# Value products of two head pairs in a row, and gates and output blocks reordered, in a two-layer sparse attention

**Profiler page.** One profiled execution on the slowest core, in us unless ns is written; L12 is line 12 of the kernel. 1 busy time (PEld: TensorE's weight loads), 2 busy tenths in 40 slices (PEclk: granted clock), 3 DMA queues, 4 the chain that ended last, 5 costly groups with the idle time before them and its releaser, 6 DMA issues.

```text
span 932.3 us, 16339 instructions
## 1 busy us (share of the span) xinstructions
PE 924.4 (99%) x6522; PEld 864.0 (93%) x6522; DVE 822.6 (88%) x1860; ACT 279.5 (30%) x629; POOL 7.2 (1%) x16
## 2 busy tenths in 40 slices
PE   9999999999999999999999999999999999999997
PEld 8889999999999988889999999999898888898886
DVE  5689999999999999969999999988899985899963
ACT  1042122212122012363132222220424563624561
POOL 0000000000000000000000000000000000000000
PEclk9999999999999999999999999999999999999999
DMA  9952666455554774756345454546952438442101
GB/s 354 402 228 69 227 217 213 178 207 195 212 185 155 242 276 124 282 222 254 119 167 204 181 221 186 200 160 211 386 191 99 155 96 288 149 162 101 33 1 45
DMA packets 38028, 177.12 MB, mean 190 GB/s; under 512 B 5168, under 2 KB 8768, under 8 KB 24512
## 3 DMA queue, kind: packets, MB, share of 16 engines
q1 hardware_dynamic: 35280, 170.00, 49.7%
q0 software_dynamic: 1152, 4.19, 2.1%
q10 hardware_dynamic: 1520, 1.89, 0.6%
HBM read 174.99 MB, written 2.65 MB: 191 GB/s over the span
## 4 chain that ended last, share of the span: by engine, by line
PE 91%; DVE 6%; DMA 1%; issue 1%; ACT 0%; DVEq 0%; POOL 0%; POOLq 0%
PE bank L1379 29%; PE bank L1451 15%; PE bank L1118 9%; PE bank L1538 6%; PE bank L1778 6%; PE bank L1764 3%; PE bank L1642 2%; PE bank L1661 2%; PE bank L1164 2%; PE bank L1584 1%; PE bank L1357 1%; PE bank L1183 1%; PE bank L1710 1%; PE bank L1190 1%; PE bank L1690 1%
## 5 line engine op out<-in xcount | busy, mean ns | idle before, releaser
L1451 PE MATMUL bank<-work,fring 128*128 128x128 f32 x1008 | 115.5, 275 | 0.0
L1451 PEld LDWEIGHTS bank<-work,fring 128*128 128x128 f32 x1008 | 114.0, 192 | 0.0
L2673 DVE SCALAR_TENSOR_TENSOR work<-work,cols 128x256 f32<-128x256 f32 x240 | 98.9, 482 | 1.0 <-ACT work L970 0.6
L1379 PE MATMUL bank<-sq,fring 128*128 128x128 f32 x640 | 84.2, 275 | 0.0
L776 ACT ACTIVATE work<-work,cols 128x256 f32<-128x256 f32 x88 | 48.1, 594 | 104.7 <-DVE work L2362 92.3
L1379 PE MATMUL bank<-ring,fring 128*128 128x128 f32 x640 | 78.0, 275 | 0.0
L1379 PE MATMUL bank<-sq,ring 128*128 128x128 f32 x640 | 78.0, 275 | 0.0
L1379 PEld LDWEIGHTS bank<-sq,fring 128*128 128x128 f32 x640 | 77.7, 192 | 0.0
L1379 PEld LDWEIGHTS bank<-ring,fring 128*128 128x128 f32 x640 | 74.7, 192 | 0.0
L1379 PEld LDWEIGHTS bank<-sq,ring 128*128 128x128 f32 x640 | 74.7, 192 | 0.0
L2375 DVE SCALAR_TENSOR_TENSOR work<-work,cols 128x256 f32<-128x256 f32 x176 | 71.5, 478 | 0.0
(11 more groups left out here) (454 smaller groups left out, 1749.8 us busy)
## 6 DMA issues: line engine op xcount, KB each, us to landing
ring<-in_ring SPq DMA_DIRECT2D x60, 1024.0 KB, 7.1
fring<-in_up SPq DMA_DIRECT2D x44, 1024.0 KB, 7.1
ada_w<-in_ada SPq DMA_DIRECT2D x48, 512.0 KB, 5.8
fring<-in_down SPq DMA_DIRECT2D x44, 512.0 KB, 4.8
fring<-in_ring POOLq DMA_DIRECT2D x4, 512.0 KB, 5.7
ring<-in_ring SPq DMA_DIRECT2D x2, 800.0 KB, 6.0
ring<-in_first SPq DMA_DIRECT2D x3, 512.0 KB, 6.0
bias_skewed<-bias_rows SPq DMA_DIRECT2D x1, 1536.0 KB, 17.5
```

The source lines that it names most:

```text
L1379: last = mm(bank[:, P * at:P * (at + 1)], w[:, k, P * c:P * (c + 1)], x[:, k, :], start=(k == 0), stop=(k == 3))
L1451: last = mm(bank[:, at + P * c:at + P * (c + 1)], w[:, P * c:P * (c + 1)], x, start=(i == 0 and at == 0 and c == 0), stop=(i == FF_STEPS - 1),
L2673: marks[c] = link(v.scalar_tensor_tensor(b_y[:, c, :], b_a[:, c, tap:tap + T], col("conv_w_2", 124 * l + 4 * tap + c), b_y[:, c, :], ALU.m ...
```

**Starting point.**

| what | before |
|---|---|
| median of 3 runs | 934.62 us (934.04 to 934.65) |
| profiled execution, its own time | 934.1 us |
| its span in the trace | 932.3 us |
| TensorE matmul busy | 924.4 us (99%) |
| TensorE weight load busy | 864.0 us (93%) |
| VectorE busy | 822.6 us (88%) |
| ScalarE busy | 279.5 us (30%) |
| granted TensorE clock | 0.999 |
| share of the chain that ended last | TensorE 91%, VectorE 6% |

**Task.**

```python
def second_block(x, c, ...):
    for l in range(DEPTH):                       # DEPTH = 2, 256 positions, width 1024
        ...
        y_conv = conformer_conv(u_val, u_gate, ...) * jax.nn.silu(g_conv)     # 512 channels, 31 taps
        y_attn = dsa_attention(c_q, c_kv, ...) * jax.nn.silu(g_attn)          # 8 heads x 64
        y = jnp.concatenate([y_conv, y_attn], axis=-1) @ w_out[l]
        x = x + gate[:, None, :] * rmsnorm_2(y, g_post[l])
# inside dsa_attention, for each head:
#   logits = q . kv + bias, masked to the selected keys
#   probs  = softmax(logits)
#   o      = (probs @ kv_selected) @ w_uv
```

**Patch.** The turned probabilities get four buffers in place of two; the two new ones lie in space that holds the indexer's queries earlier in the layer. The value products of pairs 0 and 1 are both made at `i = 5` (before: at 3 and 5), those of pairs 2 and 3 both at `i = 9` (before: at 7 and 9), and pair 2 goes to bank 1. VectorE's gate of pair 0 moves from head 4 to head 5, behind the taps; that of pair 2 moves behind the centring of the convolution branch. The output block `mix(1, 0, 4, 6)` moves ahead of the wait for the gate of pair 2.

```diff
         pt_sb = [sqf[:, DIAG * 4:DIAG * 5], nwt[:, 0:DIAG]]
+        pt_four = pt_sb + [W(4096 + DIAG * i, 4096 + DIAG * (i + 1)) for i in range(2)]
...
-        O_BANK = (4, 5, 4, 0)
+        O_BANK = (4, 5, 1, 0)
...
-                        nc.scalar.activation(pt_sb[(n - 1) % 2], pb[2 + (n - 1) % 2][:, 0:DIAG], ACT.Copy)\
+                        nc.scalar.activation(pt_four[(n - 1) % 4], pb[2 + (n - 1) % 2][:, 0:DIAG], ACT.Copy)\
...
-                    if i % 2 and i >= 3:
-                        pair = (i - 3) // 2
-                        pe.wait_ge(S("pt_out"), 8 * (1 + l) + 2 * pair + 2)
-                        if pair == 2:
-                            pe.wait_ge(S("y2_attn"), 4 * l + 1)
-                        if pair == 3:
-                            pe.wait_ge(S("max_done"), 8 * (1 + l) + 7)
-                        bank = pb[O_BANK[pair]]
-                        for b, lo in ((0, 0), (1, P)):
-                            for half in range(2):
-                                h = 2 * pair + half
-                                pt = pt_sb[half][:, 0:T] if b == 0 else pt_sb[half][:, T:DIAG]
-                                last = mm(bank[64 * half:64 * half + 64, lo:T], b_vals[:, b, 64 * h:64 * h + 64], pt,
-                                          start=(b == 0), stop=(b == 1), skip_group_check=True)
-                        last.then_inc(S("o_done"), 1)
+                    if i in (5, 9):
+                        pe.wait_ge(S("pt_out"), 8 * (1 + l) + i - 1)
+                        if i == 9:
+                            pe.wait_ge(S("max_done"), 8 * (1 + l) + 8)
+                        for pair in ((0, 1) if i == 5 else (2, 3)):
+                            bank = pb[O_BANK[pair]]
+                            for b, lo in ((0, 0), (1, P)):
+                                for half in range(2):
+                                    h = 2 * pair + half
+                                    pt = pt_four[h % 4][:, 0:T] if b == 0 else pt_four[h % 4][:, T:DIAG]
+                                    last = mm(bank[64 * half:64 * half + 64, lo:T], b_vals[:, b, 64 * h:64 * h + 64], pt,
+                                              start=(b == 0), stop=(b == 1), skip_group_check=True)
+                            last.then_inc(S("o_done"), 1)
...
+                mix(1, 0, 4, 6)
                 pe.wait_ge(S("y2_attn"), 4 * l + 3)
                 mix(0, 0, 6, 7)
                 mix(0, 1, 6, 7)
-                mix(1, 0, 4, 6)
                 ss(sums(l, VAR), pb[3][:, 0:T], b_ysq[:, 0, :])
...
                         taps((2, 3), 2)
-                        if n_head == 4:
-                            gate_attention(0)
                         reciprocals(n_head)
                     elif n_head == 5:
                         taps((2, 3), 2)
+                        gate_attention(0)
                         reciprocals(5)
...
-                gate_attention(2)
                 assert done_taps == [TAPS - 1] * CC
                 dve.wait_ge(S("ss_done"), sums_on_pe(l, MEAN))
...
                     .then_inc(S("yn_done"), 1)
+                gate_attention(2)
                 gate_attention(3)
```

**Forecast.** The prediction took TensorE to bound the layers' attention: 0.65 us of moved products less 0.23 us of earlier resumption, 0.4 us a layer, 0.8 us in all (0.5 with smaller slack elsewhere); forecast 935.2 us, range 933.8 to 936.5 us.

**Outcome.** New time over old: 1.0012, so close to no change.

| what | before | after |
|---|---|---|
| median, 22 runs each | 934.46 us | 935.49 us (934.80 to 936.53) |
| ratio, 95% interval | | 1.0012 (1.0007 to 1.0018) |
| profiled execution, its own time | 934.1 us | 935.33 us |
| its span in the trace | 932.3 us | 933.5 us |
| TensorE matmul busy | 924.4 us (99%) | 924.8 us (99%) |

The account below looks back on a forecast made before the run.

Parts of the forecast that it names:

- The joints: Value products on TensorE: each of two merges per layer saves one pair of joints, 0.23 us; 0.9 us in all without waits.
- The wait that takes it back: Before head 7's transposes: TensorE arrives 1.1 us earlier, then waits about 0.9 us for ScalarE's scaling.
- The size, where the forecast was low: Both attention layers: 0.4 us later per layer, 0.8 us in all; smaller slack elsewhere can make it 0.5.
- the 0.23 us by which VectorE's chain was to start earlier: VectorE before head 6: it waited 0.28 us for scores that come 0.23 us earlier, so its chain gains about 0.23 us.
- the prediction's own sum: TensorE, per layer: resumes 0.23 us earlier, still has 0.65 us of moved products to do, so 0.4 us later.
- The gates: Gates moved behind the centring fall into VectorE's idle time and release the output blocks in time, behind a 0.9 us block.
- The way to a clearly slower kernel: At the output blocks: late gates also hold TensorE by 0.6 us a layer, 936.7 us; chance of over 0.2% slower 0.13.
- The rival: At i = 5: two groups before head 6's scores idle VectorE 0.92 us, not 0.28, causing the loss; no chance given.

**Why the prediction was right, and which term was mis-sized.**

The main cause of the measured loss is that the value products of the third pair of heads were moved away from a place where they cost TensorE nothing, to one where they cost 0.65 us a layer. In the second layer, from the block ahead of the seventh head's transposes to the transposes of the eighth and last head, TensorE took 3.89 us with these products (889.15 to 893.04 us) and 3.89 us without them (889.73 to 893.62 us): waits took their place. With only the third and fourth pairs' products merged, the kernel lost 1.30 us in the stretch that holds both attention loops, all of the loss (the full change: 1.22 us; medians 935.49 us against 934.46 us, ratio 1.0012, interval 1.0007 to 1.0018). With only the first two pairs merged it lost nothing there (-0.08 us). The medians of these two runs were 935.56 and 934.41 us.

- **The joints.** The prediction held that each merge saves one pair of joints between 64-column and 128-column weights, 0.23 us, and so 0.46 us a layer if nobody waits. Up to the start of the next instruction, a single group costs TensorE 0.88 us with its joints, and the two groups in a row took 1.54 us (the sums before them start at 894.87 and need 0.43 us; the next block starts at 896.84). Two single ones take 1.76 us, so a merge saves 0.22 us. That term was right. The Trainium skill's page "TensorEngine Tiling (Array Packing)", section Key Properties, says that changing the tiling mode, and not merely the tile, drains TensorE. The traces agree in that no joint lies between two groups of the same shape: the second group starts 0.10 us after the first one's last product (885.99 and 886.09 us), about what a product of 128 columns takes.
- **The wait that takes it back.** The prediction held that TensorE, without the third pair's products, comes early to the transposes of the last head and waits there for the scaled probabilities. This was right. The reciprocal at 892.57 us, the scaling from 892.76 and the transposes at 893.62 follow one another at once. The wait only begins earlier than it said, one head before: TensorE loses 0.37 us before the transposes of the seventh head, 0.10 us behind them, for ScalarE's copy of gate products, and 0.44 us up to those of the last. When 0.86 us of other products per layer was put there, those transposes started at 893.63, 3.89 us behind the start of the block once more, and the stretch with both loops became 1.74 us shorter.
- **The size, where the forecast was low.** It said 0.4 us later per layer, and 0.5 to 0.8 us in all; the trace shows 0.61 us a layer and 1.22 us in all. The term that was mis-sized is the 0.23 us by which VectorE's chain was to start earlier, because the scores of the seventh head would come earlier. The transposes just ahead of them came only 0.04 us earlier, counted from the block ahead of the third head's transposes (877.26 to 886.26 us before, 877.89 to 886.85 after), and the last reciprocal 0.05 us. Without the first pair's products, TensorE meets a wait of 0.20 us already before the transposes of the third head, again for ScalarE's scaling, and this eats most of the saved joints of the first merge. With 0.05 us in place of 0.23, the prediction's own sum, 0.65 us of moved products less what the chain gains, gives 0.60 us a layer. The range of 933.8 to 936.5 us holds either size, so the time alone does not test this term.
- **The sum per layer.** From start to start in the second layer, before and after: up to the third head's transposes 2.62 and 1.93 us, -0.69; where the first pair's products now stand beside the second's 2.62 and 3.28, +0.66; around the transposes of the last two heads 3.89 and 3.89, nothing; where the third pair's now stand beside the fourth's 1.32 and 1.97, +0.65. Together +0.62 us; over the whole way, 877.26 to 895.61 and 877.89 to 896.84, it is +0.60.
- **The gates.** The prediction held that the gates moved behind the centring would still release the output blocks in time. They did: they ended at 897.45 us, and TensorE, with eight products of 0.216 us from 896.84 on, asked for them at 898.57. From the end of the value products to the last output blocks it took 16.94 us in both kernels (895.61 to 912.55, 896.84 to 913.78). The prediction had called the block ahead of that wait 0.9 us long; it is 1.73 us. The way to a clearly slower kernel, late gates that hold TensorE, did not come about.
- **The rival.** VectorE's idle time before the seventh head grew from 0.28 to 0.92 us, since two groups of value products in a row stand ahead of that head's scores. It is not the cause: with only the first two pairs merged it is 0.92 us too, and nothing is lost; with only the last two merged it is 0.29 us, and all is lost. Most of it is idle time that moved: before, VectorE waited 0.71 us for the scores of the fourth head, and after, it hardly waits there.

That the wait would also go if the reciprocal of the last head were formed earlier was not tried.

**What to carry to other kernels.**

Before work is moved to be done in one go, ask for each place that it leaves whether the engine would wait there without it: the saving of a merge (here 0.22 us) counts only if the engine has other work ready at the place left behind. Read that from the margin between the last arriving input and the start of the next instruction. Before the last head's transposes it was 0.05 us in the kernel before, no more than the 0.06 us seen where TensorE does wait; so nothing of the 0.88 us that left there was gained. When such a wait opens, look for ready work behind it; half an output block brought forward took it in and turned a loss of 1.22 us into a gain of 0.52 us in the trace. In the timed runs the loss is gone (933.95 us); a gain on the kernel before (934.19 us, ratio 0.9996, interval 0.9987 to 1.0005) is not shown.

**What the runs showed of the hardware.**

The matmul rows hide most of such a wait. TensorE's busy share is 99% in all five traces, and before the last transposes of the changed kernel its row says 0.17 us idle, where the starts show a wait of 0.34 us; the row of the weight load, which had run ahead, says 0.58 us. The Trainium skill's page "Perfetto Trace Analysis", section Tensor Engine Instruction (MATMUL, LD_WEIGHTS), says that a matmul's end is computed from its size and not observed. This fits: the modelled end of the last product (893.44, from 891.45 and 1.99 us) lies 0.16 us behind the time at which the next one could have started, 893.28, for a single product's row is 0.38 us long while the next one starts 0.216 us later.

Parts of the program that no change touched differ between profiled executions by as much as the effect, for a cause that is not known: the same gate products start at 726.59, 726.88, 726.89, 727.53 and 727.78 us in the five traces. The spans alone put the kernel with the filled wait 0.4 us above the kernel before (932.7 and 932.3 us), where the stretch puts it 0.52 us below; within the stretch, the differences that the experiments forecast came out to 0.1 us.
